# Two transformer blocks on one core: the SSD stage with one sum pass a head, a clip a head ahead, a gate a round sooner, and weight splitting on GpSimd

## The diff under test

The head's sums are spread by one 512-column pass into one of two banks (3 and 4), without the mask. VectorE's new diag_clipped takes, for all four blocks, the lesser of the sum and the negated shift, so that the exponent isn't above zero, and writes it to a buffer of two (clipped). ScalarE's exponentials read the parts beside the diagonal from the bank, tell TensorE that the bank is free (row_used), and then read the diagonal blocks from clipped. The z tile alternates between banks 0 and 5 and zt between two buffers; TensorE makes z_tile(pair + 1) in round pair, and the first gates tile in the last round. The running sums stand on either side of pair_values. gated_pair comes a round later in VectorE's order. The squares and their additions move from ScalarE and VectorE to GpSimd, which also makes the low halves of eight slabs, from the third z slab to the second gates slab, in four pieces of 512 columns each. Group 2's score block moves to bank 7. In the gates the last group's root comes between tiles 1 and 2 on ScalarE, and VectorE's weight_tail stands after the second of a group's four tiles.

```diff
+    clipped = at("clipped", [2, S], f32, 10 * K)
-    zt = at("zt", [S], f32, A + 54 * K)
+    zt = [at(f"zt_{n}", [S], f32, place) for n, place in enumerate((A + 54 * K, 14 * K))]
...
-        return ((1, 0), (2, 0), (6, 0), (2, 384))[j]
+        return ((1, 0), (2, 0), (7, 0), (2, 384))[j]
-    near_banks, far_banks = [banks[n] for n in (5, 7)], [banks[n] for n in (3, 4)]
+    sum_banks, z_banks = [banks[n] for n in (3, 4)], [banks[n] for n in (0, 5)]
...
@@ ScalarE
             def half_tanh(pair):
                 act.wait_ge(sem("tile_done"), 2 * SLAB0["z"] + pair + 1)
-                if pair:
-
-                    act.wait_ge(sem("z_used"), pair)
-                do.tell(fn(zt[:], banks[0][:], ACT.Tanh, scale=0.5), "z_tanh", pair + 1)
+                if pair >= 2:
+
+                    act.wait_ge(sem("z_used"), pair - 1)
+                do.tell(fn(zt[pair % 2][:], z_banks[pair % 2][:], ACT.Tanh, scale=0.5), "z_tanh", pair + 1)
...
             def exponentials(hd):
-                act.wait_ge(sem("bc2_done"), hd + 1)
+                act.wait_ge(sem("diag_clipped"), hd + 1)
                 e2, shift = p2[hd % 4], nac_col[:, :, hd:hd + 1]
...
+                if hd >= 4:
+
+                    act.wait_ge(sem("pv2_done"), TOK * (hd // 2 - 1))
+                for j, lo, hi, used in paired(0):
                     if j < TOK - 1:
-                        ins = fn(e2[:, used + P:used + hi - lo], far_banks[hd % 2][:, lo + P:hi], ACT.Exp, bias=shift[:, j, :])
+                        ins = fn(e2[:, used + P:used + hi - lo], sum_banks[hd % 2][:, lo + P:hi], ACT.Exp, bias=shift[:, j, :])
...
+                            do.tell(ins, "row_used", hd + 1)
+                for j, lo, hi, used in paired(0):
+                    ins = fn(e2[:, used:used + P], clipped[:, hd % 2, lo:lo + P], ACT.Exp, bias=shift[:, j, :])
+                    if j != TOK - 2:
+                        do(ins)
+                    else:
+                        do.tell(ins, "e2_made", hd + 1)
...
             for hd in range(2):
                 exponentials(hd)
             for pair in range(XS_T):
+                half_tanh(pair)
                 if pair + 1 < XS_T:
                     for hd in (2 * pair + 2, 2 * pair + 3):
                         exponentials(hd)
-                half_tanh(pair)
-                if pair:
-                    pair_square(pair - 1)
                 if pair % 2:
                     weight_head(SLAB0["z"] + pair // 2 + 2)
-            pair_square(XS_T - 1)
-
-
-            for g in range(SSD_G):
+
+            def group_root(g):
                 act.wait_ge(sem("group_mean"), g + 1)
                 do.tell(fn(rs_g[:, g, :], group_banks[g][:], ACT.Sqrt, bias=eps), "group_root", g + 1)
 
+            for g in range(SSD_G - 1):
+                group_root(g)
+
             for t in range(16):
+                if t == 2:
+                    group_root(SSD_G - 1)
...
@@ VectorE
-                if n % 2:
+                if n % 2 and n < XS_T + BC_T - 1:
                     weight_tail(SLAB0["xbc"] + n // 2 + 2)
...
-                    do.tell(dve.tensor_tensor(total, total, group_square(pair), ALU.add), "square_added", pair - pair // 4)
+                do.tell(dve.scalar_tensor_tensor(y, zt[pair % 2][:], 0.5, y, ALU.mult, ALU.mult), "z_used", pair + 1)
+
+            def diag_clipped(hd):
+                dve.wait_ge(sem("bc2_done"), hd + 1)
+                if hd >= 2:
+
+                    dve.wait_ge(sem("e2_made"), hd - 1)
+                do.tell(dve.scalar_tensor_tensor(clipped[:, hd % 2, :].rearrange("p (j t) -> p j t", j=TOK),
+                                                 nac_col[:, :, hd:hd + 1].to_broadcast([P, TOK, P]), -1.0,
+                                                 sum_banks[hd % 2][:].rearrange("p (j t) -> p j t", j=TOK),
+                                                 ALU.mult, ALU.min), "diag_clipped", hd + 1)
...
+            for hd in range(2):
+                diag_clipped(hd)
+            weight_tail(SLAB0["z"] + 1)
             masked_scores(0)
             for hd in range(2):
                 weighted_scores(hd)
+            diag_clipped(2)
 
             for pair in range(XS_T):
-                new_group = pair % 4 == 3 and pair + 1 < XS_T
-                if new_group:
-                    gate(pair)
+                if pair + 1 < XS_T:
+                    diag_clipped(2 * pair + 3)
+                if pair:
+                    gated_pair(pair - 1)
+                gate(pair)
+                if pair % 4 == 3 and pair + 1 < XS_T:
                     masked_scores(pair // 4 + 1)
                 if pair + 1 < XS_T:
-                    for hd in (2 * pair + 2, 2 * pair + 3):
-                        weighted_scores(hd)
-                if not new_group:
-                    gate(pair)
-                if pair:
-                    add_square(pair - 1)
-                gated_pair(pair)
-                if pair % 2:
-                    weight_tail(SLAB0["z"] + pair // 2 + 2)
-            add_square(XS_T - 1)
+                    weighted_scores(2 * pair + 2)
+                    if pair + 2 < XS_T:
+                        diag_clipped(2 * pair + 4)
+                    weighted_scores(2 * pair + 3)
+            gated_pair(XS_T - 1)
             for g in range(SSD_G):
                 dve.wait_ge(sem("group_root"), g + 1)
...
+                    if k % 4 == 1:
+                        if g == 0:
+                            dve.wait_ge(sem("w_split"), SLAB0["gates"] + 2)
+                        weight_tail(SLAB0["gates"] + g + 2)
...
@@ GpSimd
+            for pair in range(XS_T):
+                pool.wait_ge(sem("z_used"), pair + 1)
+                do(pool.tensor_tensor(group_square(pair), xbc[:, pair, :], xbc[:, pair, :], ALU.mult))
+                if pair % 4:
+                    total = group_total(pair // 4)
+                    do.tell(pool.tensor_tensor(total, total, group_square(pair), ALU.add), "square_added", pair - pair // 4)
+                if pair % 2:
+                    n = SLAB0["z"] + pair // 2 + 2
+                    pool.wait_ge(sem("w_split"), n)
+                    pool.wait_ge(sem("w_head"), n + 1)
+                    for first in range(0, SLAB, S):
+                        part = slice(first, first + S)
+                        ins = pool.tensor_tensor(w_lo[:, n % SLOTS, part], raw[:, n % SLOTS, part],
+                                                 w_hi[:, n % SLOTS, part].bitcast(f32), ALU.subtract)
+                        if first + S < SLAB:
+                            do(ins)
+                        else:
+                            do.tell(ins, "w_split", n + 1)
...
@@ TensorE
             def running_sums(hd):
                 if hd >= 2:
 
-                    pe.wait_ge(sem("e2_made"), hd - 1)
-                picked, near = pick[:, hd:hd + 1].to_broadcast([P, P]), near_banks[hd % 2]
-                pe.matmul(far_banks[hd % 2][:, P:S], picked, acum_parts[:, P:S], start=True, stop=True)
-                pe.matmul(near[:], picked, acum_parts[:], start=True, stop=False)
-                pe.matmul(near[:].rearrange("p (j t) -> p j t", j=TOK), causal16, ident16.unsqueeze(1).to_broadcast([P, TOK, P]),
-                          start=False, stop=True).then_inc(sem("bc2_done"), 1)
+                    pe.wait_ge(sem("row_used"), hd - 1)
+                pe.matmul(sum_banks[hd % 2][:], pick[:, hd:hd + 1].to_broadcast([P, P]), acum_parts[:], start=True, stop=True)\
+                  .then_inc(sem("bc2_done"), 1)
...
-                        pe.wait_ge(sem("ys_made"), 4 * g - 1)
-                    elif g and j == 0:
                         pe.wait_ge(sem("s2_taken"), 2 * g)
                     bank, first = score_place(j)
                     last = pe.matmul(banks[bank][:, first:first + hi - lo], xbc[:, XS_T + g, P * j:P * j + P],
...
             def z_tile(pair):
                 slab, m = SLAB0["z"] + pair // 2, pair % 2
                 pe.wait_ge(sem("w_split"), slab + 1)
-                if pair:
-
-                    pe.wait_ge(sem("bank_free"), FREED["z"] + pair)
+                if pair != 1:
+
+                    pe.wait_ge(sem("bank_free"), FREED["z"] + pair - 1)
                 for k in range(KT):
-                    last = three(banks[0][:], weights(slab, KT * m + k), (h3_hi[:, k, :], h3_lo[:, k, :]), k == 0, k == KT - 1)
+                    last = three(z_banks[pair % 2][:], weights(slab, KT * m + k), (h3_hi[:, k, :], h3_lo[:, k, :]), k == 0, k == KT - 1)
+                last.then_inc(sem("tile_done"), 1)
+
+            def gates_tile(t):
+                pe.wait_ge(sem("w_split"), slab + 1)
+                for k in range(KT):
+                    last = three(banks[m][:], weights(slab, KT * m + k), (h3_hi[:, k, :], h3_lo[:, k, :]), k == 0, k == KT - 1)
                 last.then_inc(sem("tile_done"), 1)
...
-                pe.wait_ge(sem("s2_taken"), 2 * min((pair + 1) // 4, SSD_G - 1) + 1)
...
```

(63 more changed lines are left out.)

11 lines of the change are left out of this document (3 added, 8 removed).

## The program it belongs to

```python
a_cum = cumsum(a)                                   # per head, over tokens
decay = exp(where(causal, a_cum[l] - a_cum[s], -inf))
y = einsum(scores * decay, x * dt)                  # per head
y = y + xs * d_skip
y = y * silu(z)                                     # z = h @ w_z, the gate
y = rms_norm(y over each group of 512) * norm_g
```

## Where the time went without the edit

| | |
|---|---|
| median of three runs | 1744.72 us (1741.11 to 1748.9) |
| profiled execution | 1743.19 us, of which the profile spans 1741.4 |
| TensorE busy | 1678.2 us (96%) |
| VectorE, ScalarE, GpSimd busy | 1092.7, 739.3, 65.8 us |
| SSD stage | about 794 to 960 us, gates to 1054 |

### One profiled run, no edit

The page is one execution under the profiler, slowest core; times in us unless marked ns, Lnnn a source line. Parts: engine busy times, 40 slices in busy tenths (PEclk is TensorE's granted clock), DMA queues, the critical chain, the costliest instruction groups (busy, mean ns, idle before and its releaser), DMA issues.

```text
span 1741.4 us, 19963 instructions
## 1 busy us (share of the span) xinstructions
PE 1678.2 (96%) x7783; PEld 1326.5 (76%) x7783; DVE 1092.7 (63%) x1397; ACT 739.3 (42%) x1040; POOL 65.8 (4%) x90
## 2 busy tenths in 40 slices
PE   5999989999999999998999999998999999999998
PEld 2888767888888887885666788875668888888887
DVE  3788856532454567876767855546868796652364
ACT  3433413221222245558776323537842354441241
POOL 0005000000000000000000000001310000000000
PEclk9999998999999999999999999998999999999999
DMA  9454321222222232221111222220012222222222
GB/s 383 173 197 171 121 94 56 97 97 98 95 96 98 97 141 73 97 97 49 49 49 53 75 93 93 89 99 25 1 64 106 97 97 97 97 97 97 97 97 97
DMA packets 25422, 174.18 MB, mean 100 GB/s; under 512 B 2800, under 2 KB 3184, under 8 KB 5104
## 3 DMA queue, kind: packets, MB, share of 16 engines
q1 hardware_dynamic: 21440, 146.52, 23.5%
q10 hardware_dynamic: 3888, 26.38, 3.8%
HBM read 168.69 MB, written 4.19 MB: 99 GB/s over the span
## 4 chain that ended last, share of the span: by engine, by line
PE 79%; DVE 11%; ACT 6%; issue 2%; DMA 2%; ACTq 0%; DVEq 0%
PE bank L1512 24%; PE bank L1514 24%; PE bank L1513 24%; ACT p L378 2%; DVE w_lo L852 2%; DMA ada_chunk<-ada 2%; ACT pt L378 1%; DVE p L1260 1%; PE bank L2022 1%; PE bank L1877 1%; PE bank L1711 1%; PE bank L1693 1%; DVE rs_g L1284 1%; PE bank L1997 1%; ACT w_hi L378 1%
## 5 line engine op out<-in xcount | busy, mean ns | idle before, releaser
L1512 PE MATMUL bank<-h,w_hi 128*128 128x512 f32 x1200 | 478.3, 399 | 15.0 <-DVE zt L1226 5.0
L1514 PE MATMUL bank<-h,w_lo 128*128 128x512 f32 x1200 | 471.2, 393 | 0.0
L1513 PE MATMUL bank<-h,w_hi 128*128 128x512 f32 x1200 | 471.0, 393 | 0.0
L378 ACT ACTIVATE w_hi<-raw 128x2048 fp32r<-128x2048 f32 (+1 forms) x129 | 246.5, 1911 | 333.6 <-DMA raw<-slabs 329.2
L852 DVE TENSOR_TENSOR w_lo<-raw,w_hi 128x2048 fp32r<-128x2048 f32 (+1 forms) x129 | 294.6, 2284 | 103.0 <-ACT w_hi L378 99.2
L1512 PEld LDWEIGHTS bank<-h,w_hi 128*128 128x128 f32 x1200 | 227.7, 190 | 67.5 <-issue 18.4
L1513 PEld LDWEIGHTS bank<-h,w_hi 128*128 128x128 f32 x1200 | 227.6, 190 | 47.8 <-issue 1.2
L1514 PEld LDWEIGHTS bank<-h,w_lo 128*128 128x128 f32 x1200 | 227.5, 190 | 47.8
L1512 PE MATMUL bank<-a_hi,w_hi 128*128 128x512 f32 x432 | 168.4, 390 | 1.7 <-DVE a_lo L858 1.7
L1514 PE MATMUL bank<-a_hi,w_lo 128*128 128x512 f32 x432 | 168.3, 390 | 0.0
L1513 PE MATMUL bank<-a_lo,w_hi 128*128 128x512 f32 x432 | 168.3, 390 | 0.0
(11 more groups left out here) (340 smaller groups left out, 2264.0 us busy)
## 6 DMA issues: line engine op xcount, KB each, us to landing
raw<-slabs SPq DMA_DIRECT2D x127, 1024.0 KB, 4.8
ada_chunk<-ada ACTq DMA_DIRECT2D x24, 1024.0 KB, 7.3
x<-x_in SPq DMA_DIRECT2D x4, 1024.0 KB, 8.8
spill_x<-x SPq DMA_DIRECT2D x1, 2048.0 KB, 12.0
x<-spill_x SPq DMA_DIRECT2D x2, 1024.0 KB, 6.6
out<-x SPq DMA_DIRECT2D x8, 256.0 KB, 2.0
raw<-slabs SPq DMA_DIRECT2D x2, 768.0 KB, 4.3
inv<-inv ACTq DMA_DIRECT2D x1, 1024.0 KB, 6.9
```

What stands on the lines that cost most here:

```text
L378: return act.activation(out, in_, f, **kw)
L1512: pe.matmul(out, w[0], a[0], start=start, stop=False)
L1513: pe.matmul(out, w[0], a[1], start=False, stop=False)
L1514: return pe.matmul(out, w[1], a[0], start=False, stop=stop)
```

## Timing with the edit

Run time went up by 0.88%.

The changed kernel takes **1759.52 us** (median; 1759.37 to 1760.64) against 1743.71 for the kernel before on the same chip: ratio **1.0088**, 95% interval 1.0064 to 1.0113, slower by 0.9%. The forecast was 1752 in a range of 1730 to 1769. The profiled execution has a span of 1757.5 us, 16.1 more than before, and a mean granted clock of 0.978 where it was 0.986.

The account below looks back on a forecast made before the run. It took the SSD stage as bound by TensorE in most rounds, elsewhere by the ScalarE, VectorE, gate chain. Stage +16.8 us and exit -8.2 gave +8.6 on the profiled 1743.2: 1752 us, range 1730 to 1769.

Parts of the forecast that it names:

- GpSimd's chain: SSD stage: after an odd pair's z_used, GpSimd's square, addition and four low-half pieces in a row, done at 13.1 us.
- the clock: SSD stage: TensorE's half clock after a stall costs 1.3 us, charged to four double rounds without scores, not three with.
- What is late next: SSD stage: after odd pair q, tile q+3 waits for GpSimd's low half, 4.3 us, or 2.1 with scores.
- GpSimd's price: GpSimd's 512-wide instructions: 1.2 us each with 0.08 between, ends 1.06 (operands in one tile) and 1.27 (two tiles).
- Taking turns: GpSimd and VectorE instructions with two SBUF operands take turns, whole ones; those reading one operand from PSUM don't.
- fp32r: GpSimd's low-half subtractions writing fp32r: no extra cost taken; a further pass of 0.692 us bounds it from above.
- The loop: SSD stage: the next odd pair's z_used follows the delayed pair_values, so a double round takes 21.4 us at full clock.
- Sums, clip and gate: SSD stage, nothing else late: double rounds of 17.1 us, 19.4 with scores; clip costs TensorE nothing, gate wait goes.
- Exit: From the last pair_values to tile 2 of the gates: 13.0 us in place of 21.2, a gain of 8.2.
- the rest of the gates: Gates after tile 2: runs at TensorE's pace as now, VectorE's groups earlier by about the same; no change.
- the two engines' instructions don't clash: Rival, SSD stage: weighted products fall between GpSimd's instructions or run side by side; stall 1.5 us, 1728 us; chance 0.20.
- fp32r is a second pass: Rival: GpSimd's subtraction into fp32r costs 0.69 us more on each piece, giving 1778 us; chance 0.20.

Follow-up runs that it names:

- the filled stall: The changed kernel with 16 extra 512-column matmuls, results dropped, ahead of each of the four z or gates tiles that wait longest: 1750.25 us, ratio 1.0041.
- the gates' order: The changed kernel with VectorE's last part of the gates' low halves issued ahead of the last group's reciprocal: 1757.14 us, ratio 1.0082.

## Review

### Why the prediction came out as it did

The forecast of a slowdown by GpSimd's chain was right in its mechanism, and came out 7.5 us low (+8.6 for +16.1 of span): 4.3 in the stage, 3.0 in the gates, the rest up to pair 1 and at the exit, the way from the last pair_values to tile 2 of the gates. The 1759.5 lies half a microsecond above the 1740 to 1759 that the forecast gave its own mechanism. The upper end of that had GpSimd at 1.27 and the clock falling in all seven turns; that the time comes out so near it is in part chance, as the 3.0 of the gates were in no bound.

**Right, with its number.** *What is late next.* Tile q+3 waits for GpSimd's low half and for nothing else. The chain ends 13.1 + 2.3 = 15.4 us after the start of pair_values by the working, 15.4 to 15.7 by the trace; the stalls are 4.46 (5.10 in the last turn) and 2.0 to 2.3 for 4.3 and 2.1. *GpSimd's price.* With nothing beside it the square took 1.04, the addition 1.29, within 0.02 of the ends taken from the earlier trace rows. The reason given for the two ends does not hold: the addition's operands lie in one tile too (xbc<-xbc in its row), yet it took the price of two tiles. The square reads the same columns twice; what makes the difference no run takes apart. *Taking turns.* The product averages 1755 ns, GpSimd's sixty instructions 94.4 / 60 = 1.57 us; the clip, ys_made and the gate, which read one operand from PSUM, kept their 0.69 to 0.75 beside GpSimd. *fp32r.* No second pass: 1.63 on average with the time lost to VectorE in it, and 4.53 for one of 2048. (The Trainium skill, GPSIMD Engine Reference, section 3.1, has 4497 ns for 2048 elements; that row agrees.) *The loop.* 21.26 and 21.60 at full clock, for 21.4. *Sums, clip and gate.* 16.82 and 19.01 us a double round once the slab is early, for 17.1 and 19.4; the clip waits for TensorE, not TensorE for it. *Exit.* 12.4 for 13.0.

**Mis-sized: the clock.** The step "I charge that to the four double rounds without scores, not to the three with them" took 4 x 1.3 = 5.2. It fell in five turns: in the four without scores, and after one stall of 2.33 but not after those of 1.99 and 2.30. And each fall was dearer: from tile to pair_values those five took 7.91, 7.56, 8.34, 7.53 and 7.88. At full clock it is 5.92, and 5.68 for the last, which has no sums pass behind it (972.40 - 966.72 with its stall filled): 1.6 to 2.4 lost each, 9.9 in all. The row it came from the earlier trace rows was over within four k-steps of three matmuls, a shorter fall than any of these five. The 1.1 us set for the first turn did not come here (21.26). In the profiles of the filled stall and of the gates' order, whose kernels are the same up to there, TensorE was 1.6 us sooner at pair 1, and the tile started 16.8 after its pair_values, 1.1 later than in the other turns. Seven turns of 21.4 and the 9.9 are 159.7, for 160.4 measured.

**Missed: the rest of the gates.** "The rest of the gates runs at TensorE's pace, as now" failed. VectorE's chain of reciprocals, products, splits and low halves is 9.6 to 9.7 us busy in each 10 there (990 to 1040). TensorE came to one slab 1.87 us before its low half was done, where the kernel before waited 0.7, and the clock fell behind that wait too: +3.0. The step had VectorE's groups earlier by about as much as TensorE. Measured from the last pair_values, TensorE's tile 2 came 8.7 us earlier, and VectorE's last product of the groups 1.2: 1017.2 - 955.9 = 61.3 before, 1037.8 - 977.7 = 60.1 after. With that one low half moved ahead of the last reciprocal, the profile has neither the wait nor the fall.

**The rivals.** That the two engines' instructions don't clash (1728) is out: they did, in every turn. That fp32r is a second pass is out. What no rival named is that the change's gains stood apart from the chain: 23 us with the low halves on VectorE, 26 with them ahead in GpSimd's queue. In the sum they were hidden in TensorE's wait.

**Open.** Why the clock fell after a stall of 2.33 and not after one of 2.30 no run here tells; with four other stalls filled it fell after one of 2.30 and not after one of 2.31, so the length of the stall alone does not decide it.

### What to carry to other kernels

When a buffer lets a consumer run a round sooner, look up what else that consumer needs and give it the new due time: work in a queue behind an unrelated wait keeps the old one. Order a helper engine's queue by due time, the prefetch ahead of what nobody waits for; here that was worth 41 us for a move of five lines, with no instruction made faster. Price a stall of TensorE as the stall and the half clock that may follow it, each fall in these turns another 1.6 to 2.4 us, and count the stalls that were cheap on paper as well.

### What the runs showed that was not expected

GpSimd's 512-wide square, both operands the same columns, takes 1.04 us, and its addition of different columns of the same tile 1.29. One GpSimd instruction of 2048 held a 0.69 us instruction of VectorE to 3.37, and a product of 1.49 to 5.42. In the gates of the changed kernel even a cast of VectorE, with one operand, took 1.39 (at 987.56) beside GpSimd's pieces, and 0.43 behind them. And 64 products whose results nobody reads made the kernel some 8 us faster, since TensorE came out of the stalls that they filled at 2.4 GHz and not at 1.2.
